# A decoder trunk on one core: more filler products ahead of the dense block, and separate banks for its second pair of gate and up sums

## The chip, the core and the metric

The kernel runs on one core of one Trainium2 chip. The core has a matrix engine (TensorE, PE in the rows; PEld is its weight load), a vector engine (VectorE, DVE), a scalar engine (ScalarE, ACT), GpSimd (POOL) and SyncE (SP), which only issues transfers here. Products are summed in PSUM, which has 8 banks of 512 float32 columns on each of 128 partitions. The engines run side by side, each through its own list of instructions in order, and meet at semaphores. The metric is the device time of one execution in microseconds; smaller is better.

## What is computed

Two layers of a decoder trunk on 256 tokens of width 1024. Layer 0 is a recurrent block followed by a dense SwiGLU; layer 1 is a sliding-window attention followed by 8 experts of which each token uses two. The change lies in the dense SwiGLU and the normalisation just ahead of it:

```
def swiglu(h, w_gu, w_down):
    g, u = jnp.split(h @ w_gu, 2, axis=-1)
    return (jax.nn.silu(g) * u) @ w_down
...
        x = x + (1 + g1[:, None, :]) * y
        h = modulate(x, ffn_norm[l], sh2, sc2)
        if l % 2 == 0:
            y = swiglu(h, f_w_gu[l // 2], f_w_down[l // 2])
```

`modulate` is an RMS norm with a scale and a shift; here `h` is 256 x 1024, `w_gu` 1024 x 6144 and `w_down` 3072 x 1024, all float32.

## The kernel before

Activations lie transposed (features on partitions, 256 tokens along the row), in 8 chunks of 128 features. To keep float32 accuracy at the fast product rate, each operand is split into a rounded high part and the remainder: a weight product is three products of 128x128 by 128x256 (high by high, high by low, low by high; lines 1736 to 1738). ScalarE makes the high part of the weights (`dhi`, line 815), VectorE the low part (`dlo`, line 1189); for the normed activations they are `fh` (ScalarE, line 822) and `fl` (VectorE, line 1223), for the hidden ones `gh` (ScalarE, line 838) and `gl` (VectorE, line 1237).

The hidden width is worked through in 12 pairs of 128-feature blocks. Pair t has four steps (t, 0) to (t, 3) for gate and up, two input chunks each, and two steps (t, 4) and (t, 5) for the down product, one hidden block each. A step is 24 products. The list `dense_steps` orders them by hand: (0, 0) to (0, 3), (1, 0) to (1, 3), (0, 4), (0, 5), (2, 0) to (2, 3), (1, 4), (1, 5) and so on, so the down steps of a pair come one pair later. Below, "step 5" and the like count from 0 in this list: steps 0 to 3 are pair 0, steps 4 to 7 pair 1, steps 8 and 9 the down steps of pair 0.

The gate and up sums of a pair lie in banks 0 and 1 (one bank for each hidden block: gate in the first 256 columns, up in the rest). When a pair is done, ScalarE takes the SiLU of the gate half (line 835), VectorE multiplies it by the up half (line 1233) and raises `hid_done`. TensorE waits for `hid_done` before it writes the next pair into the same two banks. The down products sum over all pairs in banks 4 to 7: of the 8 output chunks k of a down step, chunks 0 to 3 lie in banks 4 and 5, chunks 4 to 7 in banks 6 and 7.

VectorE goes through its own list, step for step: the low part of the step's weights, the product of SiLU and up where a pair has just ended, `gl` one step later, and in between one or two operations of 128x512 (lines 1058 and 1060), which add up a conditioning vector for later layers. `dhi` and `dlo` have four slots; the loads into the weight ring are issued by SyncE when a slot has been used.

Ahead of the dense block the sums of squares end, and ScalarE and VectorE make the norm: root, reciprocal, then chunk by chunk the normed activations and their two parts. Meanwhile TensorE runs `keep_clock`: filler products of 128x512 bf16 whose result nobody reads (line 1552), 12 of them at this place, into bank 2.

Of the kernel before, what the change touches and what calls it, by code (L numbers as in the profile page):

```python
# [27 lines left out]
ALU = mybir.AluOpType  # L28
ACT = mybir.ActivationFunctionType
AX = mybir.AxisListType  # L30

P = 128
D = 1024
SEQ = 256
# [13 lines left out]
WB = 4  # L48
# [24 lines left out]
def build(nc, x, c, positions, inv_freq, ada_w, ada_b, mix_norm, ffn_norm, a_w_in, a_conv_w, a_conv_b,  # L73
# [3 lines left out]
    with ctx:  # L77
        def sb(name, shape, dt=F32):
            return ctx.enter_context(nc.sbuf_tensor(name, shape, dt))

        def sem(name):
            return ctx.enter_context(nc.semaphore(name))
# [22 lines left out]
        silu = sb("silu", [P, 2, SEQ])  # L105
# [28 lines left out]
        bank = [psum[:, i, :] for i in range(8)]  # L134
# [114 lines left out]
        silu_done = sem("silu_done")  # L249
        hid_done = sem("hid_done")  # L250
# [160 lines left out]
        def ada_ops_beside(n):  # L411

            ops = KC * ADA_IN_DENSE
            return [(10 + m // KC, m % KC) for m in range(ops * n // DSTEPS, ops * (n + 1) // DSTEPS)]
# [95 lines left out]
        def after(eng, sem, v):  # L510

            if not isinstance(v, int) or v > 0:
                eng.wait_ge(sem, v)
# [37 lines left out]

        ada_bank = lambda v: bank[2 + v % 2] if v < 26 else bank[3][:, 4 * (v - 26):4 * (v - 26) + 4]
        row_bank = lambda v: bank[6 + v % 2]

        score_bank = lambda j: bank[2 + j]
        rows_bank = lambda i: bank[(6, 7, 0, 1)[i]]
# [126 lines left out]
        def _(act):  # L683
# [68 lines left out]
            def ada_copy(v):  # L752

                act.wait_ge(ada_rows, v - 9)
                if v > 10:
                    act.wait_ge(ada_mm, v)
                nc.scalar.activation(sums[:, :], bank[2 + v % 2][:, 0:P], ACT.Copy).then_inc(ada_rowed, 1)
# [47 lines left out]
            def dense_hi(n):  # L805

                t, part = dense_steps[n]
                if part == 0 or (part == 4 and t % 2 == 0):
                    slot, at = full_at[name_of[("gu", t) if part == 0 else ("down", t // 2)]]
                    act.wait_ge(ring_full[slot], at)  # L810
                if n >= WB:
                    act.wait_ge(dense_used, n - WB + 1)
                else:
                    act.wait_ge(mix_done, KC)
                nc.scalar.activation(dhi[:, n % WB, :], dense_raw(t, part), ACT.Copy).then_inc(dhi_ready, 1)  # L815
# [7 lines left out]
            for n, (t, part) in enumerate(dense_steps):  # L823
                if n >= WB:
                    dense_hi(n)
                for v, at in ada_sum_at_step.items():
                    if at + WB == n:
                        ada_copy(v)

                m = t - 1 if part < 4 else t  # L830
                if (part == 0 and t) or (m == PAIRS_DENSE - 1 and part == 4):
                    act.wait_ge(dense_used, dense_steps.index((m, 3)) + 1)
                    after(act, gl_ready, m)
                    for i in range(2):
                        nc.scalar.activation(silu[:, i, :], bank[i][:, 0:SEQ], ACT.Silu).then_inc(silu_done, 1)
                if (part == 1 and t) or (m == PAIRS_DENSE - 1 and part == 4):
                    act.wait_ge(hid_done, m + 1)
                    nc.scalar.activation(gh[:, m % 2, :, :], silu[:, :, :], ACT.Copy).then_inc(gh_ready, 1)
# [179 lines left out]
        def _(dve):  # L1018
            step = Signal(dve_step)
            v_ = nc.vector  # L1020
# [166 lines left out]
            def dense_lo(n):  # L1187
                dve.wait_ge(dhi_ready, n + 1)
                v_.tensor_tensor(dlo[:, n % WB, :], dense_raw(*dense_steps[n]), dhi[:, n % WB, :].bitcast(F32),  # L1189
                                 ALU.subtract).then_inc(dlo_ready, 1)  # L1190
# [33 lines left out]
            for n, (t, part) in enumerate(dense_steps):  # L1224
                if n >= WB:
                    dense_lo(n)
                if n == DSTEPS // 2:
                    angles()
                m = t - 1 if part < 4 else t
                if (part == 0 and t) or (m == PAIRS_DENSE - 1 and part == 4):  # L1230
                    for i in range(2):
                        dve.wait_ge(silu_done, 2 * m + i + 1)
                        ins = v_.tensor_tensor(silu[:, i, :], silu[:, i, :], bank[i][:, SEQ:2 * SEQ], ALU.mult)
                    ins.then_inc(hid_done, 1)
                if (part == 1 and t) or (m == PAIRS_DENSE - 1 and part == 4):
                    dve.wait_ge(gh_ready, m + 1)
                    v_.tensor_tensor(gl[:, m % 2, :, :], silu[:, :, :], gh[:, m % 2, :, :].bitcast(F32),
                                     ALU.subtract).then_inc(gl_ready, 1)
                for v, at in ada_turn_at_step.items():
                    if at + WB + 1 == n:  # L1240
                        ada(v)
                for v, k in ada_ops_beside(n):
                    ada_chunk(v, k)
# [4 lines left out]
            for i in range(4):  # L1248
                for a in range(2):
                    k = 2 * i + a  # L1250
# [290 lines left out]
        def _(pe):  # L1541
            mm = nc.tensor.matmul

            def transposed(dst, src, i=ident):
                return nc.tensor.transpose(dst, src, i)
# [3 lines left out]
            def keep_clock(b, times):  # L1549

                for _ in range(times):
                    mm(b, ident[:, :].bitcast(BF16)[:, 0:P], half_ones, start=True, stop=True)
# [7 lines left out]
            for i in range(4):  # L1560
                for a in range(2):
                    for n in range(NB):
                        last = transposed(bank[(0, 1, 6, 7)[i]][:, (2 * a + n) * P:(2 * a + n + 1) * P],
                                          xin[:, n, (2 * i + a) * P:(2 * i + a + 1) * P], ident[:, :])
# [156 lines left out]
            for a in range(KC):  # L1721
                mix_out(a, KC - 2)
                last = mix_out(a, KC - 1)
# [2 lines left out]
                if a % 2 and a > 2:  # L1726
                    stats(1, [a // 2 - 1])
            stats(1, [3])
            keep_clock(bank[2][:, :], 12)


            def stationary_split(o, w, xs, start, stop):

                hi, lo = dhi[:, w[0], w[1]:w[1] + P], dlo[:, w[0], w[1]:w[1] + P]

                mm(o, hi, xs[0], start=start, stop=False, skip_group_check=True)  # L1736
                mm(o, hi, xs[1], start=False, stop=False, skip_group_check=True)  # L1737
                return mm(o, lo, xs[0], start=False, stop=stop, skip_group_check=True)  # L1738

            for n, (t, part) in enumerate(dense_steps):  # L1740
                if part == 0 and t:
                    pe.wait_ge(hid_done, t)
                if part == 4:
                    pe.wait_ge(gl_ready, t + 1)
                pe.wait_ge(dlo_ready, n + 1)
                if part < 4:
                    for a in range(2):
                        k = 2 * part + a
                        if t == 0:
                            pe.wait_ge(fl_ready, k + 1)  # L1750
                        for c in range(4):
                            half, i = c // 2, c % 2
                            last = stationary_split(bank[i][:, SEQ * half:SEQ * (half + 1)], (n % WB, 512 * a + P * c),
                                                    (fh[:, k, :], fl[:, k, :]), k == 0 and half == 0, k == KC - 1)
                else:
                    i = part - 4
                    for k in range(KC):
                        last = stationary_split(bank[4 + k // 2][:, SEQ * (k % 2):SEQ * (k % 2) + SEQ], (n % WB, P * k),
                                                (gh[:, t % 2, i, :], gl[:, t % 2, i, :]),
                                                t == 0 and i == 0 and k % 2 == 0, t == PAIRS_DENSE - 1 and i == 1)  # L1760
                last.then_inc(dense_used, 1)
                for v, at in ada_turn_at_step.items():
                    if at == n:
                        ada_turn(v)
                for v, at in ada_sum_at_step.items():
                    if at == n:
                        ada_sums(v)
# [9 lines left out]
            for n in range(NB):  # L1777
                T, b = acc_bank()
                for k in range(KC):
                    if n == 0:  # L1780
                        pe.wait_ge(h_done, 8 + k + 1)
                    last = mm(b[:, :], H[:, k, n * P:(n + 1) * P], w_kv_[:, k, :], start=k == 0, stop=k == KC - 1)
# [125 lines left out]
            for k in range(KC):  # L1908
# [4 lines left out]
                for n in range(NB):  # L1913
                    last = mm(bank[5][:, n * E:(n + 1) * E], H[:, k, n * P:(n + 1) * P], rt_w[:, k, :],
                              start=k == 0 and n == 0, stop=k == KC - 1, skip_group_check=True)
# [83 lines left out]
            for n, (kind, e, t, h) in enumerate(moe_units):  # L1999
# [16 lines left out]
                for i in range(4):  # L2016
# [5 lines left out]
                    if kind == "d":  # L2022
                        last = down_step(t, h, i, w)
                    else:
                        last = in_step(kind, e % 2, h, i, w)
# [73 lines left out]
```

## Time and profile before

| | |
|---|---|
| time, median of 3 runs | 1414.03 us (1413.09 to 1417.39) |
| the profiled execution, its own time | 1411.24 us |
| its span, first to last instruction | 1409.5 us |
| mean granted TensorE clock | 0.989 of full |
| TensorE busy | 1365.0 us, 97% of the span |
| VectorE busy | 623.8 us, 44% |
| ScalarE busy | 263.3 us, 19% |
| dense block, first to last product | 142.6 to 361.3 us of the span |

Times in rows are microseconds from the span's start. The last column of a group's row is the time its engine sat idle just before it and what ended most of that; a timeline row has it in brackets. The granted clock is told as a share of full speed: 1.00 is 2.4 GHz, 0.50 is 1.2 GHz. Products are pipelined and their ends are modelled: from one product of a step to the next there is 0.12 us, though each row shows 0.28.

### The profile page before, as it was taken

The page shows a single profiled execution, that of the slowest core. Times are in us where ns is not written, and L with a number is a line of the kernel's source. Part 1 is how long each engine was busy: PE and PEld are TensorE (multiplying, and loading weights), DVE is VectorE, ACT ScalarE, POOL GpSimd, SP SyncE. Part 2 cuts the span into 40 slices and gives each one's busy share as a digit, 9 for nine tenths or more (in the row PEclk, how much of TensorE's full clock was granted, in tenths as well). Part 3 has the DMA queues.
Part 4 walks back from the last instruction along what each step waited for, and adds up shares of the span by engine and source line. Part 5 has one row for each costly group of instructions (what it writes and reads, how often), then busy time and mean ns, then how long its engine had stood idle before and what let it go on. Part 6 is the DMA issues. An engine that isn't in the chain of part 4 may idle for free. (4 is left out here: it accounts for less than half of the span.)

```text
span 1409.5 us, 33553 instructions
## 1 busy us (share of the span) xinstructions
PE 1365.0 (97%) x15337; PEld 1051.9 (75%) x15338; DVE 623.8 (44%) x1323; ACT 263.3 (19%) x473; POOL 30.5 (2%) x50
## 2 busy tenths in 40 slices
PE   8999999999998999999999999999999999999997
PEld 4887999999546877677767767777677676776774
DVE  2795998988687313122332142142123213312421
ACT  3562444444426310000000000000000000000000
POOL 1000000000000020000000000000000000000000
PEclk9999999999999989999999999999999999999999
DMA  9999578998744349999999999999999999999995
GB/s 353 356 380 339 190 254 313 319 319 330 259 178 180 120 168 399 351 389 379 401 408 390 402 407 398 394 401 408 389 393 409 390 391 409 390 395 408 400 387 201
DMA packets 172834, 484.40 MB, mean 344 GB/s; under 512 B 6417, under 2 KB 33265, under 8 KB 172689
## 3 DMA queue, kind: packets, MB, share of 16 engines
q1 hardware_dynamic: 170288, 474.17, 88.3%
q0 software_dynamic: 1680, 5.90, 1.8%
q8 instruction: 122, 2.00, 0.6%
q10 hardware_dynamic: 720, 2.14, 0.4%
q14 instruction: 24, 0.19, 0.0%
HBM read 476.95 MB, written 5.24 MB: 342 GB/s over the span
## 5 line engine op out<-in xcount | busy, mean ns | idle before, releaser
L1973 PE MATMUL psum<-ring,xe 128*32 128x512 f32 (+1 forms) x5376 | 584.8, 486 | 11.0 <-DVE xe L1448 9.0
L1976 PE MATMUL psum<-ring,xe 128*32 128x256 f32 x2688 | 586.0, 379 | 0.0
L1976 PEld LDWEIGHTS psum<-ring,xe 128*32 128x32 f32 x2688 | 294.7, 110 | 114.1
L1973 PEld LDWEIGHTS psum<-ring,xe 128*32 128x32 f32 x5376 | 264.7, 110 | 46.3 <-issue 14.4
L1976 PE MATMUL psum<-ring,hT 128*32 128x256 f32 x1152 | 254.6, 381 | 0.0
L1973 PE MATMUL psum<-ring,hT 128*32 128x512 f32 (+1 forms) x2304 | 254.6, 488 | 0.0
L1418 DVE TENSOR_TENSOR hs<-sg,psum 128x768 f32<-128x768 f32 x24 | 22.9, 954 | 506.2 <-PE psum L1976 506.2
L1976 PEld LDWEIGHTS psum<-ring,hT 128*32 128x32 f32 x1152 | 127.0, 110 | 45.1 <-issue 0.5
L1973 PEld LDWEIGHTS psum<-ring,hT 128*32 128x32 f32 x2304 | 112.3, 110 | 30.7 <-issue 1.3
L1736 PE MATMUL psum<-fh,dhi 128*128 128x256 f32 x384 | 110.6, 288 | 3.7 <-DVE fl L1223 2.5
L1737 PE MATMUL psum<-fl,dhi 128*128 128x256 f32 x384 | 109.4, 285 | 0.0
L1738 PE MATMUL psum<-fh,dlo 128*128 128x256 f32 x384 | 109.3, 285 | 0.0
L962 ACT ACTIVATE sg<-psum 128x768 f32<-128x768 f32 x24 | 19.5, 812 | 478.4 <-PE psum L1976 478.4
L1426 DVE STREAM_TRANSPOSE hT<-hs 32x192 f32<-32x192 f32 x288 | 106.3, 369 | 4.3
L815 ACT ACTIVATE dhi<-ring 128x1024 fp32r<-128x1024 f32 x72 | 76.0, 1060 | 90.8 <-PE psum L1738 86.5
L1189 DVE TENSOR_TENSOR dlo<-ring,dhi 128x1024 fp32r<-128x1024 f32 x72 | 88.2, 1225 | 7.3 <-ACT dhi L815 5.1
L1736 PEld LDWEIGHTS psum<-fh,dhi 128*128 128x128 f32 x384 | 74.3, 194 | 5.0 <-issue 3.5
L1737 PEld LDWEIGHTS psum<-fl,dhi 128*128 128x128 f32 x384 | 74.5, 194 | 0.0
L1738 PEld LDWEIGHTS psum<-fh,dlo 128*128 128x128 f32 x384 | 74.4, 194 | 0.0
L1060 DVE SCALAR_TENSOR_TENSOR sqb<-ring,cact,sqb 128x512 f32<-128x512 f32 x84 | 63.0, 750 | 2.2
L1652 PE MATMUL psum<-H,ring 128*128 128x256 f32 x256 | 56.6, 380 | 0.4 <-ACT H L746 0.4
L1736 PE MATMUL psum<-gh,dhi 128*128 128x256 f32 x192 | 55.4, 289 | 0.0
(279 smaller groups left out, 1365.6 us busy)
## 6 DMA issues: line engine op xcount, KB each, us to landing
ring<-in_m_w_gu SPq DMA_DIRECT2D x96, 2048.0 KB, 21.5
ring<-in_m_w_down SPq DMA_DIRECT2D x56, 2048.0 KB, 18.5
ring<-in_ada_w SPq DMA_DIRECT2D x24, 2048.0 KB, 16.2
ring<-in_m_w_gu SPq DMA_DIRECT2D x32, 1024.0 KB, 13.9
ring<-in_f_w_gu SPq DMA_DIRECT2D x24, 1024.0 KB, 14.3
ring<-in_f_w_down SPq DMA_DIRECT2D x6, 2048.0 KB, 14.9
ring<-in_a_w_in SPq DMA_DIRECT2D x4, 2048.0 KB, 17.6
ring<-in_kv_ada_w SPq DMA_DIRECT2D x4, 2048.0 KB, 8.1
```

What stands on the lines that cost most here:

```text
L815: nc.scalar.activation(dhi[:, n % WB, :], dense_raw(t, part), ACT.Copy).then_inc(dhi_ready, 1)
L962: nc.scalar.activation(sg[:, :], gate_banks[:, 0:768], ACT.Silu).then_inc(silu_ready, 1)
L1060: then(v_.scalar_tensor_tensor(out=ada_acc(v), in0=w, scalar=cact[:, k:k + 1], in1=ada_acc(v), op0=ALU.mult, op1=ALU.add), asum if k == KC ...
L1189: v_.tensor_tensor(dlo[:, n % WB, :], dense_raw(*dense_steps[n]), dhi[:, n % WB, :].bitcast(F32), ALU.subtract).then_inc(dlo_ready, 1)
L1418: v_.tensor_tensor(hs[:, :], sg[:, :], up_banks[:, 0:768], ALU.mult).then_inc(hs_ready, 1)
L1426: v_.transpose(quad[:, 0:6, TB * j:TB * j + TB], hs[TB * j:TB * j + TB, :].rearrange("p (c g s) -> p c g s", g=4, s=32)[:, :, g, :])
L1652: return mm(side_bank(T % 4)[:, SEQ * a:SEQ * a + SEQ], w[:, k, i * P:(i + 1) * P], H[:, k, :], **how)
L1736: mm(o, hi, xs[0], start=start, stop=False, skip_group_check=True)
L1737: mm(o, hi, xs[1], start=False, stop=False, skip_group_check=True)
L1738: return mm(o, lo, xs[0], start=False, stop=stop, skip_group_check=True)
L1973: mm(banks[TB * j:TB * j + TB, c0:c0 + n], block(j, j), w[:, c0:c0 + n], start=first, stop=last, skip_group_check=True)
L1976: ins = mm(banks[TB * TBLKS:, 256 * r:256 * r + 256], block(TBLKS, r), w[:, 768:1024], start=first and r % 2 == 0, stop=last, skip_group_c ...
```

## The change

There are 23 filler products ahead of the dense block in place of 12. The gate and up sums of pair 1, and of it alone, go to banks 6 and 7 (`gu_bank`); ScalarE and VectorE read them there. TensorE's wait for `hid_done` at the start of pair 1 is left out. Since banks 6 and 7 also take the down sums of chunks 4 to 7, the first down step of pair 0 now waits ahead of chunk 4 until the hidden block of pair 1 has been read (`hid_done` at 2).

```diff
+        gu_bank = lambda t, i: bank[6 + i if t == 1 else i]
...
-                        nc.scalar.activation(silu[:, i, :], bank[i][:, 0:SEQ], ACT.Silu).then_inc(silu_done, 1)
+                        nc.scalar.activation(silu[:, i, :], gu_bank(m, i)[:, 0:SEQ], ACT.Silu).then_inc(silu_done, 1)
...
-                        ins = v_.tensor_tensor(silu[:, i, :], silu[:, i, :], bank[i][:, SEQ:2 * SEQ], ALU.mult)
+                        ins = v_.tensor_tensor(silu[:, i, :], silu[:, i, :], gu_bank(m, i)[:, SEQ:2 * SEQ], ALU.mult)
...
-            keep_clock(bank[2][:, :], 12)
+            keep_clock(bank[2][:, :], 23)
...
-                if part == 0 and t:
+                if part == 0 and t > 1:
                     pe.wait_ge(hid_done, t)
...
-                            last = stationary_split(bank[i][:, SEQ * half:SEQ * (half + 1)], (n % WB, 512 * a + P * c),
+                            last = stationary_split(gu_bank(t, i)[:, SEQ * half:SEQ * (half + 1)], (n % WB, 512 * a + P * c),
                                                     (fh[:, k, :], fl[:, k, :]), k == 0 and half == 0, k == KC - 1)
                 else:
                     i = part - 4
                     for k in range(KC):
+                        if t == 0 and i == 0 and k == 4:
+                            pe.wait_ge(hid_done, 2)
```

TensorE's list, with what each product waits for, from the start of step (0, 4): the first row is the first product of output chunk 0, the last that of chunk 4. Before:

```order
L1736 MATMUL psum<-gh,dhi 128x256 [waits dlo_ready,gl_ready]
L1737 MATMUL psum<-gl,dhi 128x256
L1738 MATMUL psum<-gh,dlo 128x256
...
L1736 MATMUL psum<-gh,dhi 128x256
L1737 MATMUL psum<-gl,dhi 128x256
L1738 MATMUL psum<-gh,dlo 128x256
```

And now, the same stretch (all line numbers are one higher here):

```order
L1737 MATMUL psum<-gh,dhi 128x256 [waits dlo_ready,gl_ready]
L1738 MATMUL psum<-gl,dhi 128x256
L1739 MATMUL psum<-gh,dlo 128x256
...
L1737 MATMUL psum<-gh,dhi 128x256 [waits hid_done]
L1738 MATMUL psum<-gl,dhi 128x256
L1739 MATMUL psum<-gh,dlo 128x256
```

No product has moved; the wait for `hid_done` stands now 12 products into step (0, 4), and no longer at the first product of pair 1. VectorE's list, the same before and now but for the line numbers, from the weights of step 4 to the product that raises `hid_done` to 2:

```order
L1190 TENSOR_TENSOR dlo<-ring,dhi 128x1024 [waits dhi_ready,dve_step]
L1234 TENSOR_TENSOR silu<-silu,psum 128x256 [waits silu_done] x2
L1061 SCALAR_TENSOR_TENSOR qw<-ring,cact,qw 128x512
L1061 SCALAR_TENSOR_TENSOR qw<-ring,cact,qw 128x512 [waits dve_step]
L1190 TENSOR_TENSOR dlo<-ring,dhi 128x1024 [waits dhi_ready,ada_sum]
L1238 TENSOR_TENSOR gl<-silu,gh 128x512 [waits gh_ready]
...
L1061 SCALAR_TENSOR_TENSOR qw<-ring,cact,qw 128x512
L1190 TENSOR_TENSOR dlo<-ring,dhi 128x1024 [waits dhi_ready,ada_sum]
L1234 TENSOR_TENSOR silu<-silu,psum 128x256 [waits silu_done] x2
```

Nothing moved here: between the two products of SiLU and up stand the low parts of six steps (5 to 10), `gl` of pair 0 and ten of the 128x512 operations.

## Rows read from the trace of the kernel before

**Rows 1.** The page: engine totals, and the group of the first gate products.

```profile
PE 1365.0 (97%) x15337; PEld 1051.9 (75%) x15338; DVE 623.8 (44%) x1323; ACT 263.3 (19%) x473; POOL 30.5 (2%) x50
...
L1736 PE MATMUL psum<-fh,dhi 128*128 128x256 f32 x384 | 110.6, 288 | 3.7 <-DVE fl L1223 2.5
```

**Rows 2.** Timeline of TensorE (start, duration, idle before), dense block's start.

```profile
137.37 2.75 PE L1552 MATMUL psum<-ones,ident 128*128 128x512 bf16 x12
142.60 0.36 PE L1736 MATMUL psum<-fh,dhi 128*128 128x256 f32 x1 [2.47 <-DVE fl L1223]
...
155.56 0.28 PE L1738 MATMUL psum<-fh,dlo 128*128 128x256 f32 x1
157.10 0.39 PE L1736 MATMUL psum<-fh,dhi 128*128 128x256 f32 x1 [1.26 <-DVE silu L1233]
157.32 0.28 PE L1737 MATMUL psum<-fl,dhi 128*128 128x256 f32 x1
...
168.59 0.28 PE L1738 MATMUL psum<-fh,dlo 128*128 128x256 f32 x1
...
170.15 0.28 PE L1736 MATMUL psum<-gh,dhi 128*128 128x256 f32 x1
...
171.59 0.28 PE L1736 MATMUL psum<-gh,dhi 128*128 128x256 f32 x1
```

**Rows 3.** Stretches: busy of PE, PEld, DVE, ACT, POOL (instructions), PEclk, DMA share, GB/s.

```profile
140.20:142.60 2.40, 0.00 (x1) 0.03 (x1) 2.33 (x6) 0.72 (x2) 0.00 (x0) 1.00 1.06 385
144.00:147.00 3.00, 3.00 (x16) 3.00 (x16) 2.93 (x9) 0.74 (x2) 0.00 (x0) 0.50 1.10 348
147.40:155.80 8.40, 8.40 (x71) 8.23 (x69) 6.27 (x10) 2.81 (x4) 0.00 (x0) 1.00 0.07 21
```

**Rows 4.** Stretches, same columns: the rest of the dense block, before the experts, the experts.

```profile
157.20:363.00 205.80, 205.80 (x1757) 200.54 (x1758) 179.57 (x246) 87.40 (x120) 0.00 (x0) 1.00 0.86 303
455.00:478.00 23.00, 23.00 (x141) 19.71 (x140) 4.22 (x12) 5.61 (x14) 0.00 (x0) 1.00 0.00 1
515.00:1400.00 885.00, 874.68 (x12077) 642.02 (x12070) 247.28 (x620) 44.52 (x83) 16.86 (x14) 1.00 1.01 391
```

**Rows 5.** Timeline: the first fl on VectorE, and ten fillers on TensorE elsewhere.

```profile
142.03 0.76 DVE L1223 TENSOR_TENSOR fl<-A,fh 128x256 fp32r<-128x256 f32 x2
...
361.46 2.33 PE L1552 MATMUL psum<-ones,ident 128*128 128x512 bf16 x10
```

**Rows 6.** Timeline of VectorE between the two products of SiLU and up.

```profile
152.82 1.23 DVE L1189 TENSOR_TENSOR dlo<-ring,dhi 128x1024 fp32r<-128x1024 f32 x1
156.29 0.75 DVE L1233 TENSOR_TENSOR silu<-silu,psum 128x256 f32<-128x256 f32 x2 [2.25 <-ACT silu L835]
156.96 1.53 DVE L1060 SCALAR_TENSOR_TENSOR qw<-ring,cact,qw 128x512 f32<-128x512 f32 x2
158.53 1.22 DVE L1189 TENSOR_TENSOR dlo<-ring,dhi 128x1024 fp32r<-128x1024 f32 x1
...
170.84 1.22 DVE L1189 TENSOR_TENSOR dlo<-ring,dhi 128x1024 fp32r<-128x1024 f32 x1
171.98 0.74 DVE L1233 TENSOR_TENSOR silu<-silu,psum 128x256 f32<-128x256 f32 x2
```

**Rows 7.** A stretch of the same time, and ScalarE's SiLU of pair 1.

```profile
156.30:172.70 16.40, 15.60 (x130) 15.60 (x131) 16.05 (x22) 8.40 (x11) 0.00 (x0) 1.00 0.74 257
...
168.91 0.66 ACT L835 ACTIVATE silu<-psum 128x256 f32<-128x256 f32 x2 [1.75 <-PE psum L1738]
```

**Rows 8.** Timeline of TensorE, the two longest waits in the attention.

```profile
409.95 1.06 PE L1545 MATMUL psum<-ident,qw 128*128 128x128 f32 x4 [2.67 <-DVE qw L1298]
...
431.83 0.66 PE L1545 MATMUL psum<-ident,qw 128*128 128x128 f32 x4 [3.09 <-DVE qw L1298]
```

**Rows 9.** Stretches behind these two waits, and a longer one at the lower clock.

```profile
410.20:413.40 3.20, 3.20 (x8) 1.65 (x7) 3.06 (x5) 0.60 (x1) 0.00 (x0) 0.50 0.00 0
...
431.80:438.00 6.20, 4.10 (x34) 2.88 (x35) 5.84 (x24) 4.96 (x20) 0.00 (x0) 1.00 1.02 409
...
492.00:505.60 13.60, 12.57 (x55) 10.70 (x54) 6.39 (x38) 2.51 (x5) 0.62 (x2) 0.50 0.19 77
```

## The prediction

> **What bounds the kernel now.** I read the engine totals of the page first: TensorE is busy for 97% of the span [rows 1], so an edit is worth what it takes from or adds to TensorE's line, and nothing else. The group of the first gate products then shows how little there is to take at the place of the change: 3.7 us of idle time before 384 products [rows 1]. The timeline of TensorE splits this into two waits: 2.47 us ahead of the dense block, for the first low part of the normed activations, and 1.26 us ahead of pair 1, for VectorE's product of SiLU and up [rows 2]. The table of stretches shows a third loss that is no wait: TensorE stood idle from 140.2 to 142.6, and from 144 to 147 it worked at a granted clock of 0.50, that is 1.2 GHz, and was back at 1.00 behind that [rows 3]. From 157.2 to 363 TensorE was busy for 205.80 of 205.80 us at 1.00 [rows 4]: behind the second wait nothing in the dense block holds it up, so whatever the change does in its first 35 us is carried whole to the block's end.
>
> It is carried to the program's end too. From 455 to 478 the transfer engines move nothing (share 0.00), since the weight ring is full and waits for TensorE; and in the expert stage TensorE is busy for 874.68 of 885 us [rows 4]. A shift of the dense block shifts all of this. The forecast is therefore a sum over the first steps of the dense block.
>
> **The eleven fillers.** Twelve fillers start at 137.37 and take 2.75 us [rows 2]; ten elsewhere take 2.33 [rows 5], so one more is (2.75 - 2.33) / 2 = 0.21 us and eleven more are 2.31. They end at 137.37 + 2.75 + 2.31 = 142.43. The first dense product needs the first `fl`, which VectorE begins at 142.03 (two take 0.76) and which lets TensorE go at 142.60 [rows 2, 5]. So the fillers fit, with 0.17 us to spare, and their own cost is nothing; by the plain mean (2.75 / 12 = 0.23) they would end at 142.64, so 0.04 us at most. What covers them is VectorE's and ScalarE's norm; were that cover gone, they would cost 2.31.
>
> What they can bring is the clock. The 96 products of pair 0 go from 142.60 to 155.56, start of first to start of last: 12.96. The same 96 products of pair 1 go from 157.10 to 168.59: 11.49 [rows 2]. Both begin with the same slow first product, so the difference, 1.47 us, is the stretch at 0.50. If TensorE no longer idles for 2.4 us there, I count **-1.47**. Nothing else is late then: at full speed `fl` stays ahead, and the low part of step 4 is ready at 152.82 + 1.23 = 154.05 [rows 6], when pair 0 would end its starts at 142.60 + 11.49 = 154.09. The bounds are 0 (the clock falls all the same) and -1.47; I take -1.47, because the twelve fillers before ran on without a fall.
>
> **The banks of pair 1.** Count from E, the end of pair 0 (155.56 + 0.28 = 155.84 before). The wait that goes ended at E + 1.26; TensorE can now begin pair 1 at 155.68, E - 0.16, which is 1.42 earlier. But it then wants the low part of step 5 after 24 products of 0.12, at E + 2.72, and VectorE, which does the product of SiLU and up and two 128x512 operations first, ends that low part at 158.53 + 1.22 = 159.75, E + 3.91 [rows 6]. Before, TensorE began step 5 at E + 4.2. So one step later nearly all of the 1.42 is given back: TensorE waits for VectorE some 1.2 us, now for another of its results.
>
> The wait that comes is dearer. Twelve products into step (0, 4) TensorE must have `hid_done` at 2, VectorE's product for pair 1. ScalarE is no problem: its SiLU of pair 1 is done at 168.91 + 0.66 [rows 7]. VectorE is: between its two products stand six low parts, `gl` and ten operations on the conditioning vector, and it works through them without a pause, 16.05 busy of 16.40 us [rows 7]. It ends the second product at 171.98 + 0.74 = 172.72 [rows 6], E + 16.88. This chain hangs on E (it starts with the SiLU of pair 0, for which VectorE had waited 2.25 us [rows 6]), its order is unchanged, and no faster TensorE shortens it; with E 1.47 earlier it starts 1.47 earlier and is as long. TensorE is released 0.06 after VectorE (157.04 to 157.10), at E + 16.94. Before, it did this product at 170.15, E + 14.31 [rows 2], and waited for nothing, because the same result was wanted only at step (2, 0), 36 products later. So: 16.94 - 14.31 = 2.63 later, and the first product after a wait takes 0.22 to the next one in place of 0.12 [rows 2], 0.10 more: **+2.73** from E on, the 1.42 included. Queued behind the waiting product are all of TensorE's later ones, in order; ScalarE waits for them with its high parts, but VectorE has its results of the next steps ready, so the delay neither grows nor is made good, since no later wait exists that could take it up [rows 4]. Other queues are not touched: no transfer is added or moved, and ScalarE and VectorE issue the same instructions, on other banks.
>
> **The clock behind the new wait.** TensorE comes to that product at about E + 14.3 and stands until E + 16.94, some 2.6 us. Before, three waits of this size stand in the trace after the program's start: 2.47 us, with 0.50 behind it [rows 2, 3]; 2.67 us, with 0.50 behind it; and 3.09 us, with 1.00 behind it [rows 8, 9]. So a fall is to be had here two times in three, and its price, with products back to back as at 144, is again 1.47. The bounds are 0 and **+1.47**; I take the fall.
>
> One page speaks against the second pair of banks. The Trainium skill, TensorE: Matmul & The Clock Gate, section "HAM oscillation — how this bites in real kernels", tells of a kernel in which double-buffered PSUM "gave no further gain". By that, the banks would be worth 0; by the rows they cost 2.73. No row here is of a kernel with the banks alone.
>
> **The sum.** -1.47 + 2.73 + 1.47 = +2.73 on the profiled execution: 1411.24 + 2.73 = 1413.97 (its span 1409.5, 1.74 around it). The median of the runs is 2.79 above the profiled execution; the same difference on the median gives 1414.03 + 2.73 = **1416.76**, 0.19% slower. A measurement of this kernel can tell about 0.3%, 4.24 us, from no change; the forecast is within that.
>
> **Rivals.**
> - The clock stays at 1.00 behind the new wait, as behind the 3.09 us one [rows 8, 9]: +1.26, 1415.29. Chance 0.28.
> - The change does what it looks like: VectorE is in time, both waits and the fall go, -1.47 - 1.42 = -2.89, 1411.14. For it: VectorE has 2.25 us of idle time ahead of its first product. Against: that idle time lies before the chain, not in it [rows 6, 7]; VectorE would have to be 2.57 us faster between the two products. Chance 0.05.
> - The banks are neutral: TensorE's waits for VectorE only change places, at step 5 for 1.2 us in place of 1.26 at pair 1, and the wait at chunk 4 costs nothing because VectorE's chain holds slack that the rows hide. Then only the clock's 1.47 is left, 1412.56. Against it is the same busy row [rows 7]. Chance 0.05. This is the page's result.
> - The fillers don't hold the clock: the fall at 144 stays and one is added behind the new wait, 2.73 + 1.47 = +4.20, 1418.23. Against: TensorE ran fillers at 1.00 just before. Chance 0.05.
> - Slower by more than 0.3%: the fall behind the new wait lasts. Between 492 and 505.6 the clock stayed at 0.50 for 13.6 us [rows 9]. At 0.50 the dense products lose between 0.36 us for each microsecond (16 of them run in 3.00 us [rows 3], 25 would at 0.12) and 0.50 (half of the speed); I take the middle, 0.43. With 13.6 us that is 5.9, and 1.26 + 5.9 = +7.2, 1421.2; it decides from (4.24 - 1.26) / 0.43 = 6.9 us of 0.50 on. For: a second wait, of 1.2 us, stands shortly before. Against: at 492 TensorE had small products, and in the dense block it is full and came back at once [rows 3]. Chance 0.07.
>
> **How the numbers follow.** The forecast has 0.50. The three runs of before lie 4.3 us apart, so a median may be off by some 2.15 either way. The range goes from the first rival less that, 1413.1, to the fourth plus that, 1420.4; outside are the second, the third and the last rival, and the edges, not over 2 in 10. Slower by over 0.3%: the last rival, a tenth of the forecast's 0.50 by the spread, half of the fourth: 0.14. Faster by over 0.3%: a part of the second rival only, 0.02. Within: 0.84.
>
> **What would show it.** In the trace after: no idle time over 0.3 us and no clock of 0.50 at the first dense products, and 11.5 us from the first to the last product of pair 0; pair 1 begins without a wait, but step 5 waits about 1.2 us for `dlo`; a wait of about 2.6 us for line 1234 twelve products into step (0, 4); 0.50 behind it or not (this tells the forecast from the first rival); and none behind that. The distance from E to the first product of step (0, 5) is 15.75 us before and should be 18.48. I am wrong if VectorE's second product of SiLU and up ends under 15 us after E, if the wait stands elsewhere, or if later waits take up the delay.

## The result, and the profile after

The changed kernel takes 1415.45 us (median of 22 runs, 1413.50 to 1417.21), the kernel before in runs beside it 1412.97 (22 runs, 1410.31 to 1417.39). The ratio is 1.0018, with a 95% interval of 1.0012 to 1.0024: 2.5 us slower (1.7 to 3.4). The forecast was 1416.8, a difference of +2.73 on the median of three runs known then, with a range of 1413.1 to 1420.4.

Of the page after, the two groups that answer to [rows 1] (the fields are the same; all line numbers are one or more higher):

```profile
span 1414.0 us, 33574 instructions
PE 1370.0 (97%) x15348; PEld 1052.9 (74%) x15349; DVE 623.9 (44%) x1323; ACT 263.1 (19%) x473; POOL 30.4 (2%) x50
...
L1737 PE MATMUL psum<-fh,dhi 128*128 128x256 f32 x384 | 110.0, 286 | 1.2 <-DVE dlo L1190 1.1
L1737 PE MATMUL psum<-gh,dhi 128*128 128x256 f32 x192 | 56.2, 293 | 2.5 <-DVE silu L1234 2.5
```

The gate and up products lost 2.5 of their 3.7 us of idle time, and what is left has another releaser: `dlo`, the low part of weights. The down products, which waited for nothing before, have the 2.5 us now. TensorE's timeline, start and duration, with the idle time before in brackets, to be laid beside [rows 2]:

```profile
137.81 5.13 PE L1553 MATMUL psum<-ones,ident 128*128 128x512 bf16 x23
143.04 0.36 PE L1737 MATMUL psum<-fh,dhi 128*128 128x256 f32 x1
...
154.51 0.28 PE L1739 MATMUL psum<-fh,dlo 128*128 128x256 f32 x1
154.63 0.28 PE L1737 MATMUL psum<-fh,dhi 128*128 128x256 f32 x1
...
158.76 0.39 PE L1737 MATMUL psum<-fh,dhi 128*128 128x256 f32 x1 [1.11 <-DVE dlo L1190]
...
171.74 0.39 PE L1737 MATMUL psum<-gh,dhi 128*128 128x256 f32 x1 [2.48 <-DVE silu L1234]
...
174.17 0.41 PE L1737 MATMUL psum<-gh,dhi 128*128 128x256 f32 x1
177.65 0.28 PE L1737 MATMUL psum<-fh,dhi 128*128 128x256 f32 x1
```

Row by row: the fillers run almost to the first dense product. Pair 0 goes from 143.04 to 154.51, 11.47 us in place of 12.96. Pair 1 begins at 154.63 without a wait. Step 5 waits 1.11 us for `dlo`. Chunk 4 of step (0, 4) waits 2.48 us for the product of SiLU and up of pair 1. The rows at 174.17 and 177.65 are the first products of step (0, 5) and of pair 2.

The stretches (busy time of PE, PEld, DVE, ACT and POOL with their instructions, then the granted clock, the share of the transfer engines and GB/s):

```profile
143.10:154.60 11.50, 11.50 (x96) 11.50 (x97) 10.93 (x22) 4.45 (x8) 0.00 (x0) 1.00 0.51 159
155.30:171.70 16.40, 12.85 (x104) 12.33 (x102) 16.05 (x22) 8.23 (x11) 0.00 (x0) 1.00 0.73 255
172.30:175.40 3.10, 3.10 (x16) 3.10 (x16) 3.05 (x4) 1.04 (x2) 0.00 (x0) 0.50 0.02 9
177.70:366.00 188.30, 188.30 (x1613) 183.15 (x1613) 158.38 (x220) 78.02 (x107) 0.00 (x0) 1.00 0.88 309
```

The first dense products have the full clock (1.00) where [rows 3] had 0.50. Between the two products of SiLU and up VectorE is as full as before, 16.05 of 16.40 us. Behind the new wait the clock is 0.50, as the forecast took it, and behind that TensorE waits for nothing in the rest of the dense block: 188.30 of 188.30 us. The delay goes on whole: the ten fillers behind the dense block begin at 361.46 before [rows 5] and at 364.64 now, 3.18 later. Of that 0.44 was there before the first dense product (143.04 against 142.60), which no part of the change explains, and 2.74 came in the block.

The two spans are 4.5 us apart, more than the block's 2.74 and those 0.44. The rest, 1.3, lies behind. In the attention this execution had the clock at 0.50 where the one before had 1.00, behind the same wait, which ends at 435.00 here and at 431.83 in [rows 8]. That is still 3.17 apart; the first product of the expert stage is 4.08 apart. The clock's stretch, then this product before and now:

```profile
435.00:438.30 3.30, 3.25 (x12) 2.27 (x12) 3.12 (x14) 1.56 (x9) 0.00 (x0) 0.50 1.03 412
...
508.70 0.63 PE L1973 MATMUL psum<-ring,xe 128*32 128x512 f32 x3 [0.67 <-ACT xe L936]
...
512.78 0.63 PE L1976 MATMUL psum<-ring,xe 128*32 128x512 f32 x3 [0.67 <-ACT xe L937]
```

So 0.9 of the rest came between that wait and the experts, and 0.4 from there on; nothing behind the dense block took the delay up.

One profiled execution of each kernel can thus not give the difference; the terms inside the block can be compared, the spans cannot.

### The profile page after: what moved, and what is told of

Its sections match the earlier page's. It is cut to its first block and busy times, and to the rows that moved or that the text cites. A ratio compares the mean times of both kernels' runs of the same rounds, so it can differ in the third digit from the quotient of the medians.

```text
span 1414.0 us, 33574 instructions
## 1 busy us (share of the span) xinstructions
PE 1370.0 (97%) x15348; PEld 1052.9 (74%) x15349; DVE 623.9 (44%) x1323; ACT 263.1 (19%) x473; POOL 30.4 (2%) x50
## 5 line engine op out<-in xcount | busy, mean ns | idle before, releaser
L1976 PEld LDWEIGHTS psum<-ring,xe 128*32 128x32 f32 x5376 | 262.4, 110 | 48.1 <-issue 12.9
```

Of the source, the lines that this page charges most:

```text
L1976: mm(banks[TB * j:TB * j + TB, c0:c0 + n], block(j, j), w[:, c0:c0 + n], start=first, stop=last, skip_group_check=True)
```

## The experiments

The theory was: the fillers save the fall of the clock at the start, where it falls; the banks cost 2.73 us because VectorE's list, which the change leaves as it was, gives the second product of SiLU and up too late; and the wait lets the clock fall again. The rivals: the slowing comes from the fillers; the banks are neutral; the wait hangs on something else than VectorE's list; the fall has nothing to do with the idle time. All ratios are against the kernel before in runs beside, with 95% intervals.

### One part alone: the fillers

```diff
-            keep_clock(bank[2][:, :], 12)
+            keep_clock(bank[2][:, :], 23)
```

> The 23 fillers alone; banks and waits as in the kernel before. My theory: the idle time of 2.47 us ahead of the dense block goes, and with it the fall of the clock at 144: pair 0 takes 11.49 us from first to last product in place of 12.96; the wait of 1.26 us at pair 1 stays. In time -1.5 us where the kernel before has the fall, 0 where it has none, so between -1.5 and 0 in the median. Rival (the fillers don't hold the clock): pair 0 stays at 12.96 and the time at that of before. If the whole +2.5 us of the change came from the fillers, this kernel would be 2.5 us slower.

Measured: ratio 0.9990 (0.9981 to 0.9998), 1.4 us faster (0.3 to 2.7). The table of stretches, pair 0 and pair 1 (columns as above):

```profile
147.20:158.50 11.30, 11.30 (x96) 11.30 (x95) 10.79 (x21) 4.46 (x8) 0.00 (x0) 1.00 0.50 159
160.10:171.60 11.50, 11.50 (x96) 11.50 (x97) 11.22 (x14) 5.88 (x7) 0.00 (x0) 1.00 0.75 253
```

Both pairs have the full clock, and pair 1 still begins behind a wait of 1.26 us, at 160.00. Pair 0 takes 11.47 us from first to last product, and 11.46 or 11.47 in each of the six other traces with 23 fillers. So the fillers are the part that gains; the slowing is not theirs.

### The other part alone: the banks and the moved wait

```diff
-            keep_clock(bank[2][:, :], 23)
+            keep_clock(bank[2][:, :], 12)
```

This is against the changed kernel.

> Banks 6 and 7 for pair 1 and the moved wait alone, with the 12 fillers of before. My theory: no wait at pair 1, one of about 1.1 us at step 5 and one of about 2.5 us at output chunk 4 of step (0, 4); the distance from the end of pair 0 to the first product of step (0, 5) is 18.5 us against 15.75; time +2.7, and up to +4.2 where the clock falls behind the new wait as well as at 144. Rival (the banks are neutral): 15.75 and +0.

Measured: ratio 1.0037 (1.0024 to 1.0050), 5.2 us slower (3.4 to 7.1). The middle is above the +2.7 to +4.2 expected, of which the upper end lies inside the interval. Its TensorE timeline at the two waits and at the dense block's start, and the clock behind the first and the last of them:

```profile
142.39 0.36 PE L1737 MATMUL psum<-fh,dhi 128*128 128x256 f32 x1 [2.47 <-DVE fl L1224]
...
158.10 0.39 PE L1737 MATMUL psum<-fh,dhi 128*128 128x256 f32 x1 [1.08 <-DVE dlo L1190]
...
171.08 0.39 PE L1737 MATMUL psum<-gh,dhi 128*128 128x256 f32 x1 [2.47 <-DVE silu L1234]
```

```profile
142.60:153.90 11.30, 11.30 (x96) 11.30 (x96) 10.79 (x21) 4.46 (x8) 0.00 (x0) 1.00 0.50 157
172.40:175.40 3.00, 3.00 (x16) 3.00 (x16) 2.96 (x4) 1.06 (x1) 0.00 (x0) 0.50 0.00 0
```

Pair 0 ends at 154.13 here (its last product begins at 153.85), and the product behind the new wait begins 16.95 us later; the forecast had 16.94. The banks are not neutral. The first wait says something of the clock too: 2.47 us of idle time ahead of the dense block, with the very same 12 fillers before it as in [rows 2], and this time no fall.

### Fewer operations in VectorE's list

The conditioning vector's operations that stand in steps 4 to 7 are put off, against the changed kernel:

```diff
-            return [(10 + m // KC, m % KC) for m in range(ops * n // DSTEPS, ops * (n + 1) // DSTEPS)]
+            by = lambda n: ops * min(n, 4) // DSTEPS if n < 8 else 6 + (ops - 6) * (n - 8) // (DSTEPS - 8)
+            return [(10 + m // KC, m % KC) for m in range(by(n), by(n + 1))]
```

> The changed kernel, and the 7 conditioning operations of steps 4 to 7 on VectorE are put off and spread over steps 8 to 71 (the same 120 operations in all). My theory (VectorE's chain sets the moved wait): VectorE reaches the product for pair 1 some 5.3 us earlier, then waits for the SiLU; no wait at step 5, at most 0.2 us at chunk 4; from the end of pair 0 to step (0, 5) 14.1 to 14.4 us against 18.5; no fall of the clock; time 1414.0 - 2.9, some 4 to 5.5 us below the changed kernel. Rival (the wait hangs on TensorE or ScalarE, or on the bank itself): the wait stays about 2.5 us and the time that of the changed kernel.

Measured: ratio 0.9984 (0.9975 to 0.9993), 2.3 us faster than the kernel before (1.0 to 3.5), while the plain medians, 1410.27 and 1413.37, lie 3.1 apart. VectorE's timeline (the row at 155.09 is the first, that at 166.94 the second product of SiLU and up), TensorE's timeline at the start of step 5, and its stretch over pairs 0 and 1 and step (0, 4):

```profile
155.09 0.75 DVE L1235 TENSOR_TENSOR silu<-silu,psum 128x256 f32<-128x256 f32 x2 [0.76 <-ACT silu L837]
156.31 1.23 DVE L1191 TENSOR_TENSOR dlo<-ring,dhi 128x1024 fp32r<-128x1024 f32 x1 [0.47 <-ACT dhi L817]
...
166.94 0.75 DVE L1235 TENSOR_TENSOR silu<-silu,psum 128x256 f32<-128x256 f32 x2 [0.84 <-ACT silu L837]
```

```profile
157.23 0.28 PE L1740 MATMUL psum<-fh,dlo 128*128 128x256 f32 x1
157.59 0.39 PE L1738 MATMUL psum<-fh,dhi 128*128 128x256 f32 x1
```

```profile
143.10:172.10 29.00, 28.92 (x240) 28.69 (x240) 26.07 (x41) 14.74 (x22) 0.00 (x0) 1.00 0.42 147
```

VectorE comes to the second product early and waits there for the SiLU; TensorE is busy for 28.92 of 29.00 us, at the full clock. From the end of pair 0 (154.35 + 0.28) to step (0, 5), which begins at 169.29, there are 14.66 us, against 15.75 before; the expectation said 14.1 to 14.4 and no wait at step 5. Most of the miss is there: step 5 begins 0.36 us after the product before it in place of 0.12, when VectorE's low part (156.31 + 1.23) ends, and that had waited 0.47 us for ScalarE's `dhi`. That ScalarE, TensorE or the banks themselves make the wait is out: none of them was touched. This version beats both kernels.

### More operations in VectorE's list

Four more of them ahead of the second product, again against the changed kernel:

```diff
+            by = lambda n: ops * n // DSTEPS + max(0, min(4, n - 4, 14 - n))
+            return [(10 + m // KC, m % KC) for m in range(by(n), by(n + 1))]
```

> The changed kernel with 4 more conditioning operations ahead of VectorE's product for pair 1 (taken from the steps behind; 120 in all). Four operations of 0.76 us make VectorE's chain 3.04 us longer. My theory: the wait at chunk 4 of step (0, 4) ends 3.0 us later after the end of pair 0, at 19.98 us in place of 16.94, the time is 3.0 us above the changed kernel, 5.5 above the kernel before, and the clock falls behind the wait. Rival (the wait hangs on TensorE, ScalarE or the bank): no change against the changed kernel.

Measured: ratio 1.0041 (1.0028 to 1.0054), 5.8 us slower than before (4.0 to 7.6). The product behind the wait, and the clock behind it:

```profile
174.89 0.39 PE L1738 MATMUL psum<-gh,dhi 128*128 128x256 f32 x1 [3.54 <-DVE silu L1235]
...
176.20:179.20 3.00, 3.00 (x16) 3.00 (x16) 2.87 (x4) 1.06 (x1) 0.00 (x0) 0.50 0.00 0
```

Pair 0 ended at 155.06, so it begins 19.83 us later, 2.88 more than in the changed kernel. The four operations made 2.88, not 3.04, since one of the four is the first of a sum, which is shorter: in the changed kernel's trace such a one is followed 0.51 us later by the next operation (159.23 to 159.74), another one 0.78 us later (161.67 to 162.45), and 3 x 0.78 + 0.51 = 2.85. The wait itself grew only from 2.48 to 3.54, mainly because TensorE had already stood longer for low parts of weights in pair 1, 1.61 and 0.97 us in place of 1.11. The clock fell behind the wait, as expected. With this and the last run VectorE's list is shown to be the cause, from both sides: 7 operations fewer and the wait is gone, 4 more and it ends 2.9 us later.

### Fillers inside the new wait

```diff
                         if t == 0 and i == 0 and k == 4:
+                            keep_clock(bank[2][:, :], 11)
                             pe.wait_ge(hid_done, 2)
```

> The changed kernel with 11 fillers (2.3 us) ahead of the wait at chunk 4, inside the 2.5 us in which TensorE stands. My theory: the product behind the wait starts as late as in the changed kernel, 16.94 us after the end of pair 0, but the clock stays at 1.00 behind it, which gives back 1.47 us in every execution in which it fell: -0.7 to -1.5 against the changed kernel, still 1 to 2 us above the kernel before. Rival (the fall has nothing to do with the idle time): 0.50 behind the wait all the same, and the changed kernel's time.

Measured: ratio 1.0011 (1.0003 to 1.0020), 1.6 us slower than before, so about 1.0 less than the changed kernel; the intervals of the two overlap, and the plain medians here, 1414.03 and 1413.37, are only 0.7 apart, so the size of this gain is loose. Its TensorE timeline and the stretch behind:

```profile
168.97 2.55 PE L1553 MATMUL psum<-ones,ident 128*128 128x512 bf16 x11
171.59 0.39 PE L1737 MATMUL psum<-gh,dhi 128*128 128x256 f32 x1
...
173.13 0.28 PE L1737 MATMUL psum<-gh,dhi 128*128 128x256 f32 x1
176.01 0.28 PE L1737 MATMUL psum<-fh,dhi 128*128 128x256 f32 x1
```

```profile
171.60:176.00 4.40, 4.40 (x36) 4.40 (x37) 4.29 (x6) 1.67 (x2) 0.00 (x0) 1.00 0.00 0
```

The product behind the wait begins 16.95 us after the end of pair 0 (154.64) as before: fillers don't shorten a wait. The 36 products up to pair 2 take 4.42 us here and 5.91 in the changed kernel (171.74 to 177.65): the fall is worth 1.49, for which the forecast had 1.47.

### Other work ahead of the new wait

In the changed kernel, chunks 0 to 3 of both down steps of pair 0 come first, then the wait, then chunks 4 to 7 of both:

```diff
+                    if t == 0 and i == 0:
+                        down(n, 0, range(4))
+                        continue
+                    if t == 0:
+                        down(n, 1, range(4))
+                        pe.wait_ge(hid_done, 2)
+                        down(n - 1, 0, range(4, KC)).then_inc(dense_used, 1)
+                        last = down(n, 1, range(4, KC))
```

> The changed kernel with the two down steps of pair 0 in another order on TensorE: output chunks 0 to 3 of both steps first, then the wait, then chunks 4 to 7 of both. 12 more products (1.44 us) lie ahead of the wait; VectorE's chain is untouched. My theory: the product behind the wait still starts at 16.94 us after the end of pair 0, but TensorE has only 24 products behind it up to pair 2 in place of 36, so pair 2 starts at 19.9 in place of 21.4; the wait is some 1.1 us and the clock doesn't fall behind it. Against the changed kernel -1.4 where its clock stayed and -2.9 where it fell; about the time of the kernel before. Rival: no change against the changed kernel.

Measured: ratio 1.0000 (0.9991 to 1.0009). The wait, the first product of pair 2, and the clock between:

```profile
172.22 0.38 PE L1737 MATMUL psum<-gh,dhi 128*128 128x256 f32 x1 [0.89 <-DVE silu L1234]
...
175.19 0.28 PE L1737 MATMUL psum<-fh,dhi 128*128 128x256 f32 x1
...
172.40:175.10 2.70, 2.70 (x24) 2.70 (x25) 2.63 (x4) 1.50 (x2) 0.00 (x0) 1.00 0.00 2
```

Pair 0 ended at 155.28: the product behind the wait begins 16.94 us later, pair 2 19.91. The wait is as late as ever, but more of TensorE's own work lies ahead of it, so pair 2 begins 1.46 us sooner than in the run with the fillers inside the wait (176.01 - 154.64 = 21.37 there), and there is no fall behind the wait. The interval lies wholly below the changed kernel's (1.0012 to 1.0024), so the rival, no change against that kernel, is out.

### VectorE in time, without the second banks

The kernel before with 23 fillers and the operations put off.

> The kernel before with 23 fillers and with the 7 conditioning operations of steps 4 to 7 put off, but pair 1 in banks 0 and 1 and the wait at its start, as before. It tells what the second banks are worth once VectorE is in time. My theory: the wait of 1.26 us at pair 1 stays, none elsewhere; 15.75 us from the end of pair 0 to step (0, 5); time that of the fillers alone, -1.4 us, so 1.1 to 1.4 above the kernel with the banks and the operations put off. Rival (putting off the operations is the gain, the banks are worth nothing): the same time as with the banks, -2.3 to -3.1.

Measured: ratio 0.9993 (0.9981 to 1.0004). The wait at pair 1 is there:

```profile
155.98 0.39 PE L1737 MATMUL psum<-fh,dhi 128*128 128x256 f32 x1 [1.26 <-DVE silu L1234]
```

From the end of pair 0 (154.72) to step (0, 5) at 170.48 there are 15.76 us, with the banks 14.66. In the trace the banks are worth 1.1 us once VectorE is in time. In the times they are not told apart: the interval here reaches from 0.9981 to 1.0004, that with the banks from 0.9975 to 0.9993.

### A fall by itself

The kernel before without its 12 fillers.

> The kernel before without the 12 fillers ahead of the dense block. It measures a fall of the clock by itself: TensorE idles there for some 5.2 us in every execution. My theory: 0.50 at the first dense products always, pair 0 takes 12.9 us or a little more from first to last product; +0.4 to +1.5 us against the kernel before, in whose executions the clock falls there only sometimes. Rival (the clock doesn't hang on that idle time): no change.

Measured: ratio 1.0008 (0.9998 to 1.0017), not clear of no change. The first product and the clock at it:

```profile
142.82 0.55 PE L1734 MATMUL psum<-fh,dhi 128*128 128x256 f32 x1 [5.06 <-DVE fl L1223]
...
143.00:148.70 5.70, 5.70 (x27) 5.70 (x28) 5.47 (x16) 2.54 (x7) 0.00 (x0) 0.50 0.99 311
149.00:156.90 7.90, 7.90 (x68) 7.90 (x68) 5.04 (x7) 1.73 (x2) 0.00 (x0) 1.00 0.01 2
```

In these two traces the clock stayed low for longer behind the longer idle time (0.50 up to 148.7 here; back at 1.00 by 147.4 in [rows 3]): pair 0 took 14.15 us from first to last product (142.82 to 156.97), where the expectation had 12.9 or a little more. That is 2.7 more than at the full clock (11.47), and 1.2 more than the 12.96 of the kernel before, which had a fall there too; the times differ by 1.1. The run thus gives the price of a longer fall in one trace, but can't tell in how many executions the kernel before falls.

## Why the prediction was right, step by step

- **The fillers fit and cost nothing.** From the start of the first filler to the first dense product there are 5.23 us in both traces (137.37 to 142.60, 137.81 to 143.04). Right.
- **The fillers save 1.47.** In the trace 1.49 (11.47 against 12.96), alone in the times 1.4. Right, though one thing was not seen: the fall is not there in every execution. The run with the banks alone idled as long at that place and kept the clock. With 23 fillers no trace of seven has the fall.
- **The wait at pair 1 comes back one step later.** It did, 1.11 us, with the releaser foreseen.
- **The new wait ends 16.94 us after pair 0, and costs 2.73.** 16.95 in the changed kernel and in two others; where the clock stayed, in the run with fillers inside the wait, step (0, 5) began 18.49 after the end of pair 0, forecast 18.48. This is the term that turned the sign, and it came from a row that shows no wait: VectorE's busy stretch [rows 7].
- **The clock falls behind the new wait, 1.47.** It fell in the profiled execution and cost 1.49, and fell in both other traces with a wait of 2.47 us or more at this place (the banks alone, and more operations). That it does so in most executions rests on these three and on the 1.0 us that the fillers inside the wait gave back, on overlapping intervals; the share is not known.
- **The sum.** The two clock terms, -1.47 and +1.47, cancel. So the measured +2.5 bears out the 2.73 of the wait, but would have come out much the same with no fall at either place; the clock terms rest on the traces and on the runs with one part each. That they cancel so exactly is in part luck, since the first fall is there in some executions and not in others.
- **The shift is carried to the end.** In the dense block yes, 2.74 at its end, and no later wait took it up: the two profiled executions are 3.18 us apart there, 4.08 at the first product of the experts and 4.5 at the end. They grow apart behind the block, at least in part by a clock fall of their own, so the size at the end holds only as far as the times show it: +2.5 measured, +2.73 forecast.

The parts alone give -1.4 and +5.2, together +3.8 where both were measured at +2.5; the intervals (0.3 to 2.7 and 3.4 to 7.1) are wide enough for that. Nothing was found that would have to be added between them.

Of the rivals, the neutral banks are shown wrong: this kernel lost 2.7 us by its second banks, and gained 1.1 in the trace, not told apart in the times, only where VectorE was made to follow. The Trainium skill, TensorE: Matmul & The Clock Gate, section "HAM oscillation — how this bites in real kernels", has a kernel in which double-buffered PSUM gave no further gain. The traces here differ from that in both directions, 2.7 us lost and 1.1 gained. The rival in which VectorE is in time was wrong for the change as made, and right of its price as soon as VectorE's list was shortened: -2.3 (1.0 to 3.5) against -2.89.

## What to carry to other kernels

Taking away a wait only moves the question to what the engine asks for next, and a moved wait must be dated by its producer's own list, not by the waiting engine's: here VectorE had its result 16.9 us after pair 0, whatever TensorE did, and no wait showed it, because the result had been wanted late. Before a buffer's reuse is moved forward, look at how full the engine is that frees it, and take optional work out of its list there first. Fillers kept the clock here but shortened no wait.

## What was not expected

The same idle time can be followed by a fall of the clock or not: 2.47 us by 0.50 in the kernel before and by 1.00 with the banks alone; the wait ending at 431.83 by 1.00 before and its like at 435.00 by 0.50 after. So a term of this kind has a size (about 1.5 us here) and a chance, and one profiled execution shows only one of its outcomes.
